# Half of the merge-gate projection as seven half-size products instead of eight, with weight sums kept in DRAM

### What is the reference?

```python
def mixer_inputs(x, pos, norm_g, w_in, lb):
    p = rms_norm(x, norm_g) @ w_in
    aq, ak, av, ag, bq, bfg, bi, bg, ma, mb = split_projection(p)
    ...

def merge_branches(x, attn_o, ag, rec_o, bg, ma, mb, g_norm, w_ba, w_bb, w_o):
    ya = (attn_o * jax.nn.silu(ag)) @ w_ba
    rn = rec_o * lax.rsqrt(jnp.mean(rec_o * rec_o, axis=-1, keepdims=True) + EPS)
    rn = rn * g_norm.astype(jnp.float32).reshape(B_HEADS, B_VAL_DIM)
    yb = (rn.reshape(bsz, t, B_WIDTH).astype(x.dtype) * jax.nn.silu(bg)) @ w_bb
    merged = jax.nn.sigmoid(ma) * ya + jax.nn.sigmoid(mb) * yb
    return x + merged @ w_o
```

### What does the change do?

The last 14 of the 16 gate blocks are taken two at a time. A pair (1024 x 256 weights) times 704 tokens is cut into two by two by two half-size products (512 inputs, 128 columns, 352 tokens). Instead of eight such products there are seven, of sums and differences of the quarters of the weights (S1 to S4) and of x (T1 to T4), in Winograd's form. `a11` and `a12` share one PSUM bank; VectorE adds the other products up from PSUM. The sums of x are made once per group (`t_mix`, `t_high`, `t_last`), after the `ag` blocks and around the first gate pair, which stays plain. The sums of weights are made in the first group (`prep`), split like other weights, written to DRAM, and read as seven half blocks in groups two and three. The weight ring is now eight half blocks; while the pairs are made in the first group, two of them hold the raw quarters of a pair. All gates are computed before all `ya`/`yb`; their sigmoids stay in `sig`.

```diff
-BLOCKS = (["ak", "av", "bf0"] + [f"aq{j}" for j in range(A_GROUP)]
-          + [f"{n}{h}" for h in range(B_HEADS) for n in ("bf", "bq", "bi", "bg")][1:]
-          + [f"ag{j}" for j in range(A_GROUP)]
-          + [f"{n}{j}" for j in range(MERGES) for n in ("ma", "mb", "wab")]
+HT = T // 2
+FIRST_PAIRS = 1
+GATES = [f"{n}{j}" for n in ("ma", "mb") for j in range(MERGES)]
+PLAIN = (["ak", "av", "bf0"] + [f"aq{j}" for j in range(A_GROUP)]
+         + [f"{n}{h}" for h in range(B_HEADS) for n in ("bf", "bq", "bi", "bg")][1:]
+         + [f"ag{j}" for j in range(A_GROUP)] + GATES[:2 * FIRST_PAIRS])
+MIXED = GATES[2 * FIRST_PAIRS:]
+BLOCKS = (PLAIN + MIXED + [f"wab{j}" for j in range(MERGES)]
           + [f"wo{hf}{kp}" for hf in range(2) for kp in range(KT // 2)])
...
+PAIRS = len(MIXED) // 2
+OPS = []
+for pair in range(PAIRS):
+    OPS += [("a11", pair)] + [("s4", pair - 1)] * (pair > 0)
+    OPS += [(n, pair) for n in ("a12", "s3", "a22", "s2", "s1")]
+OPS.append(("s4", PAIRS - 1))
+NO = len(OPS)
+OP = {o: n for n, o in enumerate(OPS)}
+OP_BANK = {"a11": 0, "a12": 0, "a22": 1, "s3": 2, "s2": 3, "s1": 4, "s4": 4}
+AHEAD = 5
+HALVES = 8
+NAMES = ([(b, i) for b in range(NP) for i in range(2)] + [(o, 0) for o in OPS]
+         + [(b, i) for b in range(NP + len(MIXED), NB) for i in range(2)])
+UNITS = len(NAMES)
+PART = {n: u for u, n in enumerate(NAMES)}
+def ring():
+    order, held = deque(range(HALVES)), {}
+    loads, place, older, nth = [0] * HALVES, {}, {}, {}
+    for g in range(GROUPS):
+        for name in NAMES:
+            if g == 0 and name == (OPS[0], 0):
+                raw = [order.popleft() for _ in range(2)]
+                below = [held[h] for h in raw]
+            if g == 0 and name == (BLOCK["wab0"], 0):
+                order.extendleft(reversed(raw))
+                held[raw[0]], held[raw[1]] = "raw_1", "raw_2"
+            h = order.popleft()
+            order.append(h)
+            u = g, *name
+            place[u], older[u], held[h] = h, held.get(h), u
+            if g or name[0] not in OP:
+                loads[h] += 1
+                nth[u] = loads[h]
+    return place, older, nth, raw, below
+PLACE, OLDER, NTH, RAW, BELOW_RAW = ring()
...
+    out += [("t_mix", 0, 0), ("t_high", 0, 0)]
+    def prep(*ops):
+        return [("prep", n, 0) for n in ops if g == 0 and n < NO]
+    firsts = PLAIN[NP - 2 * FIRST_PAIRS:]
+    for n, half in enumerate((m, s) for m in firsts for s in range(2)):
+        out += [("proj", *half), ("evac", *half)]
+        out += {2 * len(firsts) - 4: prep(0, 1), 2 * len(firsts) - 2: prep(2, 3)}.get(n, [])
+    out += [("t_last", 0, 0)] + prep(4) + [("finish", B_HEADS - 1, 0)]
+    for n in range(NO):
+        out += prep(n + AHEAD) + [("prod", n, 0)]
+        out += {NO - 3: [("fetch", 0, 0)], NO - 1: [("fetch", 1, 0), ("refill", 0, 0)]}.get(n, [])
     for j in range(MERGES):
-        out += [(n, j, s) for n in ("ma", "mb", "ya", "yb") for s in range(2)]
+        out += [(n, j, s) for n in ("ya", "yb") for s in range(2)]
...
+        def keep_to(u):
+            while kept[0] <= PART[u[1:]]:
+                v = 0, *NAMES[kept[0]]
+                sp.wait_ge(w_split, kept[0] + 1)
+                sp.dma_start(parts[kept[0]], w_unit[PLACE[v]][:].bitcast(F32)).then_inc(w_kept[PLACE[v]], 16)
+                kept[0] += 1
+        def free(v):
+            if v[0] == 0:
+                keep_to(v)
+            wait_used(sp, v)
+            wait_kept(sp, v)
...
+        def load_pair(p):
+            b = NP + 2 * p
+            def room(op):
+                v = OLDER[0, (op, p - 1), 0]
+                keep_to(v)
+            if p == 0:
+                free(BELOW_RAW[0])
+                free(BELOW_RAW[1])
+            else:
+                room("s2")
+                sp.wait_ge(s_made, 4 * p)
+            sp.dma_start(raw_1[:, 0:4, :], w[b, :, 0:4, :]).then_inc(raw_in[0], 16)
+            if p:
+                sp.wait_ge(w_split, split_count(OP["a22", p - 1]))
+            sp.dma_start(raw_2[:, 4:8, :], w[b + 1, :, 4:8, :]).then_inc(raw_in[3], 16)
+            if p:
+                room("s1")
+                sp.wait_ge(w_split, split_count(OP["s1", p - 1]))
+            sp.dma_start(raw_2[:, 0:4, :], w[b + 1, :, 0:4, :]).then_inc(raw_in[2], 16)
+            if p:
+                room("s4")
+                sp.wait_ge(w_split, split_count(OP["s4", p - 1]))
+            sp.dma_start(raw_1[:, 4:8, :], w[b, :, 4:8, :]).then_inc(raw_in[1], 16)
...
+            if g == 0:
+                for p in range(PAIRS):
+                    load_pair(p)
+            else:
+                for o in OPS:
+                    load_unit(g, o, 0)
...
+        def low(name, i):
+            u = 0, name, i
+            pool.wait_ge(w_high, PART[name, i] + 1)
...
+                if name == (BLOCK["ag0"], 1):
+                    wait_read(pool, g, last, ("attend", NCH - 1, 0), 6)
+                    pool.wait_ge(windows_out, 16 * 4 * (g + 1))
+                    pool.wait_ge(f_used, START + B_HEADS * (g + 1))
+                    x_back(t_sum[:, 2], 1, 1)
+                    x_back(t_top[:, 0], 0, 1)
...
+        def op_high(n):
+            op, p = OPS[n]
+            wait_ring(act, n)
+            if op in ("a11", "a12", "a22"):
+                act.wait_ge(raw_in[{"a11": 0, "a12": 1, "a22": 3}[op]], 16 * (p + 1))
+            else:
+                act.wait_ge(s_made, 4 * p + (1 if op == "s3" else 4))
+            act.activation(high_of((0, OPS[n], 0)), op_source(n), ACT.Copy).then_inc(w_high, 1)
...
+                elif kind == "t_high":
+                    for q, made in ((0, 2), (1, 4), (2, 4)):
+                        act.wait_ge(t_made, 4 * g + made)
+                        act.activation(t_hi[:, q], t_sum[:, q], ACT.Copy).then_inc(t_high, 1)
+                elif kind == "t_last":
+                    done = ("proj", PLAIN[-1], 1)
+                    wait_full(act, g, last, done, bank_of(g, done))
+                    act.activation(x_hi[:, 0:4, HT:T], t_one[:], ACT.Copy).then_inc(t_high, 1)
+                elif kind == "prep":
+                    op_high(a)
...
+                elif kind == "t_mix":
+                    def back(dst, k, t):
+                        v = slice(4 * k, 4 * k + 4), slice(HT * t, HT * t + HT)
+                        return dve.tensor_tensor(dst, x_hi[:, v[0], v[1]].bitcast(F32),
+                                                 x_lo[:, v[0], v[1]].bitcast(F32), ALU.add)
+                    dve.wait_ge(t_back, 2 * g + 2)
+                    back(t_sum[:, 1], 1, 0)
+                    link(back(t_top[:, 1], 0, 0))
+                    dve.tensor_tensor(t_one[:], t_top[:, 0], t_top[:, 1], ALU.subtract).then_inc(t_made, 1)
+                    dve.tensor_tensor(t_sum[:, 0], t_sum[:, 2], t_top[:, 0], ALU.subtract).then_inc(t_made, 1)
+                    dve.wait_ge(t_made, 4 * g + 2)
+                    dve.tensor_tensor(t_sum[:, 2], t_sum[:, 2], t_one[:], ALU.subtract).then_inc(t_made, 1)
+                    dve.wait_ge(t_made, 4 * g + 3)
+                    dve.tensor_tensor(t_sum[:, 1], t_sum[:, 1], t_sum[:, 2], ALU.subtract).then_inc(t_made, 1)
+                elif kind == "t_high":
+                    for i, q in enumerate((0, 1, 2)):
+                        dve.wait_ge(t_high, 4 * g + i + 1)
+                        dve.tensor_tensor(t_lo[:, q], t_sum[:, q], t_hi[:, q].bitcast(F32),
+                                          ALU.subtract).then_inc(t_split, 1)
+                elif kind == "t_last":
+                    dve.wait_ge(t_high, 4 * g + 4)
+                    dve.tensor_tensor(x_lo[:, 0:4, HT:T], t_one[:], x_hi[:, 0:4, HT:T].bitcast(F32),
+                                      ALU.subtract).then_inc(t_one_low, 1)
+                elif kind == "prep" and OPS[a][0] == "s3":
+                    n, p = a, OPS[a][1]
+                    wait_ring(dve, n)
+                    dve.wait_ge(raw_in[0], 16 * (p + 1))
+                    dve.wait_ge(raw_in[2], 16 * (p + 1))
+                    dve.tensor_tensor(w_raw[PLACE[0, OPS[n], 0]][:], raw_1[:, 0:4, :], raw_2[:, 0:4, :],
+                                      ALU.subtract).then_inc(s_made, 1)
+                elif kind == "prep" and OPS[a][0] == "s2":
+                    n, p = a, OPS[a][1]
+                    s_two = w_raw[PLACE[0, OPS[n], 0]][:]
+                    dve.wait_ge(raw_in[3], 16 * (p + 1))
+                    dve.wait_ge(s_made, 4 * p + 1)
+                    dve.tensor_tensor(raw_2[:, 0:4, :], raw_2[:, 0:4, :], raw_2[:, 4:8, :], ALU.add).then_inc(s_made, 1)
+                    wait_ring(dve, n)
+                    dve.wait_ge(s_made, 4 * p + 2)
+                    dve.tensor_tensor(s_two, raw_2[:, 0:4, :], raw_1[:, 0:4, :], ALU.subtract).then_inc(s_made, 1)
+                    dve.wait_ge(s_made, 4 * p + 3)
+                    dve.wait_ge(w_split, split_count(OP["a12", p]))
```

(208 more changed lines are left out.)

250 lines of the change are left out of this document (140 added, 110 removed).

### Where does the old version spend its time?

The page is one execution under the profiler, slowest core; times in us unless marked ns, Lnnn a source line. Parts: engine busy times, 40 slices in busy tenths (PEclk is TensorE's granted clock), DMA queues, the critical chain, the costliest instruction groups (busy, mean ns, idle before and its releaser), DMA issues.

```text
span 1604.6 us, 23255 instructions
## 1 busy us (share of the span) xinstructions
PE 1567.6 (98%) x9679; PEld 1464.7 (91%) x9679; DVE 799.8 (50%) x1302; ACT 469.6 (29%) x1002; POOL 156.4 (10%) x70
## 2 busy tenths in 40 slices
PE   6999999999999999999999999999999999999997
PEld 5988899999997799999999999779999999999975
DVE  5568786823326445676571221644567657122213
ACT  5255553322123313454220000231345422000102
POOL 1321122132323100000000000100000000000000
PEclk9999999999999999999999999999999999999999
DMA  5743344455667753222234434635322223433351
GB/s 194 236 164 126 116 159 149 161 211 198 204 216 274 276 214 121 94 82 107 83 109 161 145 141 152 245 148 196 132 83 95 97 79 113 174 137 132 132 203 72
DMA packets 53193, 245.85 MB, mean 153 GB/s; under 512 B 7136, under 2 KB 18144, under 8 KB 30816
## 3 DMA queue, kind: packets, MB, share of 16 engines
q1 hardware_dynamic: 47760, 241.99, 42.7%
q10 hardware_dynamic: 5328, 2.37, 0.5%
HBM read 172.51 MB, written 71.83 MB: 152 GB/s over the span
## 4 chain that ended last, share of the span: by engine, by line
PE 93%; DVE 5%; issue 1%; ACT 1%; DMA 0%; DVEq 0%; ACTq 0%
PE bank L997 24%; PE bank L999 23%; PE bank L998 23%; PE bank L1205 4%; PE bank L1206 4%; PE bank L1207 4%; PE bank L1176 2%; PE bank L1102 1%; PE bank L1158 1%; PE bank L1120 1%; PE bank L1172 1%; PE bank L1134 1%; PE bank L1144 1%; PE bank L1111 1%; DVE rs L949 1%
## 5 line engine op out<-in xcount | busy, mean ns | idle before, releaser
L997 PE MATMUL bank<-x_hi,w_both 128*128 128x320 f32 (+1 forms) x2016 | 659.5, 327 | 4.4 <-ACT raw L569 2.1
L999 PE MATMUL bank<-x_hi,w_both 128*128 128x320 f32 (+1 forms) x2016 | 650.5, 323 | 0.0
L998 PE MATMUL bank<-x_lo,w_both 128*128 128x320 f32 (+1 forms) x2016 | 650.1, 322 | 0.0
L997 PEld LDWEIGHTS bank<-x_hi,w_both 128*128 128x128 f32 x2016 | 379.5, 188 | 13.2 <-issue 3.1
L998 PEld LDWEIGHTS bank<-x_lo,w_both 128*128 128x128 f32 x2016 | 379.8, 188 | 0.1
L999 PEld LDWEIGHTS bank<-x_hi,w_both 128*128 128x128 f32 x2016 | 379.4, 188 | 0.0
L959 DVE TENSOR_TENSOR sig_a<-sig_a,bank 128x320 f32<-128x320 f32 (+1 forms) x48 | 25.0, 521 | 357.0 <-PE bank L999 357.0
L461 POOL TENSOR_TENSOR w_both<-w_raw,w_both 128x1024 fp32r<-128x1024 f32 x58 | 142.1, 2451 | 387.5 <-ACT w_both L491 387.5
L1205 PE MATMUL bank<-w_both,m_hi 128*128 128x512 f32 (+1 forms) x288 | 116.2, 404 | 2.6 <-issue 1.9
L1206 PE MATMUL bank<-w_both,m_hi 128*128 128x512 f32 (+1 forms) x288 | 113.9, 396 | 0.0
L1207 PE MATMUL bank<-w_both,m_lo 128*128 128x512 f32 (+1 forms) x288 | 113.6, 395 | 0.0
(11 more groups left out here) (169 smaller groups left out, 1936.2 us busy)
## 6 DMA issues: line engine op xcount, KB each, us to landing
w_both<-w_parts SPq DMA_DIRECT2D x116, 1024.0 KB, 4.8
w_parts<-w_both SPq DMA_DIRECT2D x58, 1024.0 KB, 6.6
w_raw<-in_w SPq DMA_DIRECT2D x58, 512.0 KB, 4.5
res<-in_x SPq DMA_DIRECT2D x15, 512.0 KB, 7.9
out_y<-res SPq DMA_DIRECT2D x15, 512.0 KB, 4.1
x_raw<-in_x_t SPq DMA_DIRECT2D x12, 384.0 KB, 7.3
x_raw<-in_x_t SPq DMA_DIRECT2D x12, 320.0 KB, 5.2
cos<-in_rope_cos SPq DMA_DIRECT2D x3, 352.0 KB, 4.4
```

The lines of the kernel that those rows point to most:

```text
L997: pe.matmul(out, w_h, m_h, start=first, stop=False)
L998: pe.matmul(out, w_h, m_l, start=False, stop=False)
L999: return pe.matmul(out, w_l, m_h, start=False, stop=last_of_bank)
```

### How fast was the old version?

| what | value |
|---|---|
| span of the profiled execution | 1604.6 us |
| its own time | 1606.46 us |
| PE busy | 1567.6 us (98%) |
| PE weight loads busy | 1464.7 us (91%) |
| VectorE (DVE) busy | 799.8 us (50%) |
| ScalarE (ACT) busy | 469.6 us (29%) |
| GpSimd (POOL) busy | 156.4 us (10%) |
| chain that ended last | PE 93%, DVE 5%, issue 1%, ACT 1% |
| DMA | 245.85 MB, mean 153 GB/s |

### Did it help?

New time over old: 1.073, so slower.

The changed kernel takes 1722.29 us (median of four runs, 1721.33 to 1725.48) against 1605.28 us (median of four): ratio 1.073, interval 1.071 to 1.075. The forecast was 1614 us, range 1583 to 1638. The profiled execution has a span of 1719.6 us.

A forecast was written before the change was run, and what follows sets the result against it. The prediction took TensorE to bound the gate stage and summed 1605 - 40 (fewer matmuls) + 18 (waits for x) + 29 (first group's weights) + 3 (first branch block) = 1615 us. It predicted 1614 us, range 1583 to 1638.

The forecast's parts named there:

- Seven products for eight: Gate stage: 12 fewer matmuls per pair, 252 over seven pairs and three groups, -40.3 us if TensorE stays fed.
- The cycle through the stores: First group's gate pairs: weights pass a chain of splits, late-issued stores, loads and sums, 17 to 20 us per pair.
- the period of a gate pair: First group: estimated 17 to 20 us per pair where TensorE needs 13.4; six periods give +22 to +40 us.
- the forecast wait: Start of each group's gates: TensorE waits near 6 us for the first gate bank, +18 us over three groups.
- the branch block: First branch block after the gate pairs of the first group: about +3 us.
- The sums of x: After the last `ag` product: 17.5 us of sums and copies against 11.5 us covered by free banks, +18 us.
- the 7 forecast: Groups two and three were each to gain about 7 us.
- The other side: First group: stores land fast enough for a pair every 13.4 us, only x waits remain, 1583 us; faster 0.32.

### Why was the prediction wrong?

**The main cause of the slowdown.** The forecast was 1614 us, 1583 to 1638; the kernel took 1722.29. In the first group, the ring of half blocks reuses a slot only when the half's store to DRAM has landed, and the queue issues that store only when the slot is asked for. So the makers of weights, and TensorE behind them, wait for landings of about 4 us one after another. With nothing but the stores of the gate pairs moved forward, the kernel took 1663.44 us in place of 1722.29, and a gate pair 16.6 us in place of 27.0; with nothing but the stores of the plain halves moved forward, 1684.39 us. These two are 97 us of the 117 us lost, and with the order of the first gate read also changed (1706.84 us alone) the kernel took 1602.49 us, where it was before. Bytes and arithmetic are the same in all of them.

**What was right.** Seven products for eight do remove 252 matmuls; at 0.160 us each that was put at 40.3 us. In the kernel with all three edits TensorE's busy time fell by 29.8 us, at a mean clock of 0.989 against 0.995, and groups two and three gained 11 us each. The way was forecast too: slower, because weights of the first group and the first bank after the sums of x are late. The cycle through the stores was named, and so was the lateness of their issue.

**The step that failed first: the period of a gate pair.** It was put at 17 to 20 us; it measured 26.7 us. The terms were 3 us for splitting S1, 7 us for two stores, A11 and S4, and 9 us for four stores and the sums. They measured 7.0, 7.7 and 11.9 us, and only the middle one was right. The first left out a landing: S1's copy on ScalarE needs the slot of A11, whose store was issued at 384.66 us and landed 4.0 us later, at 388.70; the copy began at 388.78. The last priced VectorE at 2 us. It took 6.5: four sums of raw quarters, 4.4 us, of which S2's took 1.7 us, not 0.7, beside GpSimd; and between them 2.1 us of adding up products, which stand there in its program. The four stores cost less than put, 5.4 us for 7 or more, since S3's sum needs the second of them only. This step alone is worth 6 periods x 8 us, about 48 us. The first group's gate stage was some 11 us longer still, by estimate, than these periods and the forecast wait explain (208 us, less 6 x 27.0, less 28.8 of TensorE's work before and after them, less 6); that part was not taken apart.

**The step that was missing: the ring of plain halves.** The sum gave the branch block 3 us and nothing to the output stage or to the next group. In the trace they cost 25 and 11 us. A store of 1 MB landed in 6.6 us, under the 7.7 us that TensorE needs for a block; a store of 0.5 MB lands in 4.0 us, and with the load's issue a half block takes 4.2 to 4.5 us, over the 3.84 us that TensorE needs for it. The unit was halved and the landing was not. In the middle of these stages the transfers of the next x and the residual hold the queue for 4.8 and 4.4 us more, and there the next load came 15.9 and 14.0 us after the one before it. With stores three units ahead the two stretches took 132.5 and 262.4 us, against 134 and 262.4 before the change. A warning stood in the rows of before: 6.6 us beside 7.7 us leaves little room, and a smaller piece halves the second of these for certain, the first only if landing goes by bytes.

**The sums of x.** A wait of about 6 us per group was forecast, and 5.9 to 6.9 us were measured. The sum behind it, 17.5 us from the last `ag` product to the reading of the first gate bank, met the 17.6 us of the second group partly by luck: the six passes took 9.7 us, not 10.7, the two copies 2.6, not 2.9, and ScalarE spent 1.28 us on loading a table, which the sum did not have. But the wait has a tail. The timeline of the matmuls of the changed kernel, second group, at the end of that wait:

```profile
958.12 0.69 PE L1280 MATMUL bank<-x_hi,w_unit 128*128 128x384 f32 x1 [5.86 <-ACT sig L737]
...
962.45 0.52 PE L1281 MATMUL bank<-x_lo,w_unit 128*128 128x384 f32 x1
962.77 0.38 PE L1282 MATMUL bank<-x_hi,w_unit 128*128 128x384 f32 x1
962.99 0.33 PE L1280 MATMUL bank<-x_hi,w_unit 128*128 128x384 f32 x1
```

After 5.9 us of waiting, the matmuls start 0.32 us apart for 4.7 us, then 0.18 us apart: the granted clock is 0.50 from 958.2 to 962.8 us and 0.99 after it, so TensorE runs at 1.2 GHz and then at 2.4 GHz. That adds about 2 us to the wait, and groups two and three gained 3.4 and 3.5 us instead of the 7 forecast. A further wait of 0.6 us for a bank came with it; the rest of the gap was not traced. Reading the first gate block before the copies gave back 15.5 us over the kernel (1706.84 us).

**The clock was not a term at all.** From 310 to 500 us the mean granted clock was 0.80. It is a consequence, since it rose from 0.86 to 0.98 between 350 and 400 us when only stores were moved. In the period read it did not lengthen the cycle either: every copy and sum of weights that waited there waited for a store, a load or another copy or sum, and none for a matmul. What the low clock cost elsewhere, in the matmuls after each wait, was not measured by itself.

**The other side** had the time at 1583 us if a pair were ready every 13.4 us. With all three edits the pairs came every 16.8 us on average, and the time was 1602.49 us, though most of the wait for the sums of x was gone as well.

### What carries over to other kernels?

When a ring is cut into smaller pieces, compare the landing of one piece with the time in which one piece is used up, and issue write-backs when the data is ready, not when the slot is needed: here a store of 0.5 MB landed in 4.0 us and one of 1 MB in 6.6 us, while the use of a piece went from 7.7 to 3.84 us. By the Trainium skill, page "DMA: Bandwidth & Descriptors", section "Anatomy of one DMA — SWDGE (gpsimd) path", a transfer has a fixed part of about 2.0 us on top of its bytes (stated there for transfers issued from GpSimd); the two landings here, from another queue and with a load beside them, lie the same way: two small ones one after the other take 4.0 x 2 us, one large one 6.6. Where a step is a cycle over several engines, go through every wait in the program, slot by slot, and put in each landing that stands behind a late issue; take each engine's other work in program order into the sum; and price a wait of TensorE of about 6 us with the matmuls at half clock that came after it here.

### What did the runs show of the hardware?

A VectorE sum of two inputs in SBUF can take more than twice its time while GpSimd works. The view of the raw quarters of the changed kernel (min/median/max ns) has the sum that makes S3 at 683 to 1264 ns and the one that makes S2 at 693 to 1732 ns, for the same 128 x 512:

```profile
L1193 DVE TENSOR_TENSOR w_raw<-raw,raw x6: 683/1226/1264, 318.2 to 457.9; 128x512 f32<-128x512 f32 x6
...
L1203 DVE TENSOR_TENSOR w_raw<-raw,raw x6: 693/1714/1732, 328.1 to 461.9; 128x512 f32<-128x512 f32 x6
```

S2's sum that started at 408.00 us, just after GpSimd had begun at 407.88, ended at 409.70, 0.54 us after GpSimd's operation; the next one, with GpSimd idle, took 0.69 us. The Trainium skill, page "SBUF — State Buffer", section "Who interferes with whom", says that a VectorE instruction with two SBUF inputs contends with a GpSimd instruction that reads SBUF. The trace agrees; the excess here, up to 1.0 us, is under one of GpSimd's 1.28 us operations.

Stores overlap when they are issued together. The four stores of 0.5 MB issued from 398.92 us on landed at 402.63, 403.90, 405.12 and 406.36 us: the first after 3.7 us, the others 1.2 to 1.3 us apart. Issued one at a time, each cost about 4 us.

In the wait of 5.9 us the clock fell (0.82 on average over it, 0.50 right after it), and TensorE ran another 4.7 us at half speed after it. Shorter waits did not always do this: after one of 1.9 us, at 397.31 us, the matmuls were 0.16 us apart from the second one on. In the kernel before, the granted clock was 1.00 over the 140 us of the gate stage that were read.
